# Cache pages laid four rows to a partition in a hybrid decoder step

### Which function is being tuned?

```python
k_past = cache_k[l][page_table].reshape(Bd, n_pages * PAGE_SIZE, SB_HEADS, SB_HEAD_DIM)
v_past = cache_v[l][page_table].reshape(Bd, n_pages * PAGE_SIZE, SB_HEADS, SB_HEAD_DIM)
o_sb = sb_decode(q, k, v, k_past, v_past, sb_bias[l])

def sb_decode(q, k_new, v_new, k_past, v_past, bias):
    ...
    z_past = jnp.einsum('bqhd,bkhd->bhqk', q, k_past).astype(jnp.float32)
    ...
    a = stick_breaking_weights(z, mask).astype(v_new.dtype)
    return (jnp.einsum('bhqk,bkhd->bqhd', a[..., :P], v_past)
            + jnp.einsum('bhqk,bkhd->bqhd', a[..., P:], v_new))

def stick_breaking_weights(z, mask):
    log_keep = jnp.where(mask, jax.nn.log_sigmoid(-z), 0.0)
    remain = lax.cumsum(log_keep, axis=z.ndim - 1, reverse=True)
    return jnp.exp(jnp.where(mask, z + remain, -jnp.inf))
```

### What does the change do?

A page of keys or values no longer spreads over all 128 partitions, one 2 KB row to each. It lies in 32 partitions, four consecutive rows (8 KB) to each, and the four pages of a unit lie one below the other. Piece `r` of a buffer now holds every fourth row of the unit, so the turned keys are written to columns `r, r+4, r+8, ...`, and the weights are read for turning with the same stride.

```diff
+KROWS = P // GP
...
                 for j, page in enumerate(numbers):
-                    sp.dma_start(kring[n % 3][:, j, :], a["cache_k"][0, bass.ds(page, 1)].rearrange("a s h d -> (a s) (h d)")
+                    sp.dma_start(flat(kring[n % 3])[KROWS * j:KROWS * j + KROWS, :],
+                                 a["cache_k"][0, bass.ds(page, 1)].rearrange("a (p r) h d -> (a p) (r h d)", r=GP)
                                  ).then_inc(S(f"cache_k_{n % 3}"), 16)
...
                 for j, page in enumerate(numbers):
-                    sp.dma_start(vring[:, n % 3, j, :], a["cache_v"][0, bass.ds(page, 1)].rearrange("a s h d -> (a s) (h d)")
+                    sp.dma_start(flat(vring[:, n % 3])[KROWS * j:KROWS * j + KROWS, :],
+                                 a["cache_v"][0, bass.ds(page, 1)].rearrange("a (p r) h d -> (a p) (r h d)", r=GP)
                                  ).then_inc(S(f"cache_v_{n % 3}"), 16)
...
-                    last = turn(ps[:, WB, P * j:P * j + P], d_e[:, P * j:P * j + P], ident[:, :])
+                    last = turn(ps[:, WB, P * j:P * j + P], d_e[:, j:512:GP], ident[:, :])
...
-                    fn(d_kt[:, n % 2, :, P * j:P * j + P], each(ps[:, TURN + j % 2, :], CT), ACT.Copy).then_inc(S("kT_act"), 1)
+                    fn(d_kt[:, n % 2, :, j:512:GP], each(ps[:, TURN + j % 2, :], CT), ACT.Copy).then_inc(S("kT_act"), 1)
...
-                    v.tensor_copy(d_kt[:, n % 2, :, P * j:P * j + P], each(ps[:, TURN + 1, :], CT)).then_inc(S("kT_dve"), 1)
+                    v.tensor_copy(d_kt[:, n % 2, :, j:512:GP], each(ps[:, TURN + 1, :], CT)).then_inc(S("kT_dve"), 1)
```

### Where does the old version spend its time?

How to read it: one execution, slowest core, us unless ns; L and a number is a source line. 1 busy time by engine, 2 the same in 40 slices (tenths; PEclk the granted TensorE clock), 3 DMA queues, 4 the chain that set the end, 5 groups by cost and what they waited for, 6 DMA issues and landing times.

```text
span 1596.8 us, 22276 instructions
## 1 busy us (share of the span) xinstructions
PE 1359.8 (85%) x8780; PEld 812.1 (51%) x8780; DVE 391.2 (25%) x691; ACT 353.0 (22%) x566; POOL 87.3 (5%) x144
## 2 busy tenths in 40 slices
PE   7999988987999999886699997969978887887880
PEld 5847444464666667554488883543333332333330
DVE  2013333343444454342011102341101110111013
ACT  2023232232545453663000001111000000000000
POOL 3000000002000000200000000010110100011000
PEclk9999998997999998998799998969989898998895
DMA  6113200005999998999671024057999999999944
GB/s 214 53 53 122 79 0 0 0 0 159 336 357 358 373 366 308 387 383 364 226 273 50 16 82 177 40 192 312 425 426 426 427 426 426 426 425 425 427 207 171
DMA packets 119639, 395.93 MB, mean 248 GB/s; under 512 B 17075, under 2 KB 25284, under 8 KB 107250
## 3 DMA queue, kind: packets, MB, share of 16 engines
q1 hardware_dynamic: 109506, 380.41, 61.4%
q0 software_dynamic: 5984, 11.18, 2.0%
q10 hardware_dynamic: 4048, 2.93, 0.6%
HBM read 386.06 MB, written 16.27 MB: 252 GB/s over the span
## 4 chain that ended last, share of the span: by engine, by line
PE 67%; SPq 9%; issue 8%; DVE 6%; DMA 5%; ACT 3%; ACTq 1%; DVEq 0%
PE ps L1087 15%; PE ps L928 7%; PE ps L1110 7%; PE ps L625 7%; PE ps L628 4%; SPq L356 4%; PE ps L931 4%; PE ps L751 4%; PE ps L986 3%; SPq L348 3%; DMA arena<-in_cache_k 3%; PE ps L762 2%; PE ps L680 2%; PE ps L684 1%; PE ps L784 1%
## 5 line engine op out<-in xcount | busy, mean ns | idle before, releaser
L1087 PE MATMUL ps<-arena 128*64 128x512 f32 x512 | 257.5, 662 | 75.4 <-issue 74.0
L1088 PE MATMUL ps<-arena 128*64 128x512 f32 x512 | 258.0, 663 | 0.0
L1087 PEld LDWEIGHTS ps<-arena 128*64 128x64 f32 x512 | 75.0, 152 | 221.6 <-issue 219.5
L751 PE MATMUL ps<-ident,arena 128*128 128x128 f32 x1024 | 148.2, 290 | 27.2 <-DMA arena<-in_cache_k 21.7
L751 PEld LDWEIGHTS ps<-ident,arena 128*128 128x128 f32 x1024 | 116.7, 147 | 96.8 <-issue 65.6
L1304 ACT ACTIVATE arena<-ps 128x512 f32<-128x512 f32 x192 | 108.4, 595 | 170.8 <-PE ps L751 170.7
L625 PE MATMUL ps<-mixers,arena 128*128 128x272 f32 x512 | 123.5, 404 | 0.5 <-DVE mixers L1448 0.5
L928 PE MATMUL ps<-mixers,arena 128*128 128x272 f32 x512 | 118.7, 393 | 0.0
L625 PEld LDWEIGHTS ps<-mixers,arena 128*128 128x128 f32 x512 | 99.9, 196 | 22.1 <-DVE mixers L1448 0.6
L928 PEld LDWEIGHTS ps<-mixers,arena 128*128 128x128 f32 x512 | 97.2, 190 | 20.2 <-issue 0.2
L628 PE MATMUL ps<-arena,mixers 128*128 128x512 f32 (+1 forms) x240 | 105.4, 594 | 0.0
(11 more groups left out here) (319 smaller groups left out, 1387.6 us busy)
## 6 DMA issues: line engine op xcount, KB each, us to landing
arena<-in_cache_k SPq DMA_DIRECT2D x256, 256.0 KB, 5.2
arena<-in_cache_v SPq DMA_DIRECT2D x256, 256.0 KB, 5.1
arena<-in_w_gate_exp SPq DMA_DIRECT2D x32, 2048.0 KB, 27.7
arena<-in_w_up_exp SPq DMA_DIRECT2D x32, 2048.0 KB, 32.1
arena<-in_w_down_exp SPq DMA_DIRECT2D x22, 2048.0 KB, 23.6
mixers<-in_w_down_exp SPq DMA_DIRECT2D x10, 2048.0 KB, 23.0
arena<-in_w_in SPq DMA_DIRECT2D x7, 2048.0 KB, 9.5
arena<-in_w_in SPq DMA_DIRECT2D x8, 1024.0 KB, 7.9
```

The source lines that it names most:

```text
L751: last = turn(ps[:, TURN + j % 2, P * c:P * c + P], kring[n % 3][:, j, P * c:P * c + P], ident[:, :])
L1087: mm(ps[0:BLK, 1 + u, :], own, wgv[w][:, k, :], start=k == 0, stop=k == KD - 1)
L1088: last = mm(ps[BLK:P, 1 + u, :], own, wuv[w][:, k, :], start=k == 0, stop=k == KD - 1)
```

### How long did it take before?

| | before |
|---|---|
| median of 3 runs | 1597.78 us |
| the profiled execution | 1598.59 us |
| its span in the trace | 1596.8 us |
| TensorE busy | 1359.8 us (85%) |
| VectorE busy | 391.2 us (25%) |
| ScalarE busy | 353.0 us (22%) |
| moved by DMA | 395.93 MB, mean 248 GB/s |
| granted TensorE clock, mean | 0.919 |

### What did the forecast say?

The prediction took the page loads to bind, with the path into a page's 32 partitions as the new limit: loads of 526 us instead of 374, 152 us more on the kernel before, gave 1750 us, between 1575 and 1855 us.

### What happened to the run time?

The kernel now needs 11.3% more time.

| | before | after |
|---|---|---|
| median | 1597.53 us (4 runs, 1594.39 to 1600.62) | 1777.41 us (4 runs, 1770.25 to 1783.57) |
| ratio to before, with 95% interval | | 1.1133 (1.11 to 1.1166) |
| span of the profiled execution | 1596.8 us | 1768.5 us |
| DMA packets under 8 KB | 107250 | 41714 |

The kernel became 11% slower, about 180 us. The page of the kernel after shows where: the DMA share and the rate in 40 slices, now of 44.2 us, and the chain that ended last.

What follows compares the result with a forecast made beforehand.

Steps and rivals of the forecast that it cites:

- the loads bind the stage: Page stage before: DMA engines busy 0.90 to 1.05 from 450 to 750 us, 134.2 MB taking 374 us at 359 GB/s; TensorE close behind.
- the way into the few partitions of a page becomes the limit: Page loads: a page writes 32 partitions instead of 128; if that halves the best rate to 213 GB/s, loads take 630 us.
- some engines run ahead to other pages: Page loads: some engines reach next pages, in other partitions, giving about 255 GB/s and 526 us.
- The size of the term: Page loads: 526 us at about 255 GB/s instead of 374 us, so 152 us more, all on the path.
- the strided copies fall into the wait: Page stage: strided copies and 64 strided transposes are small beside the loads' loss and hide while TensorE waits for pages.
- The other side, 1568 us,: Page stage: engines spread, loads reach 426 GB/s, 315 us; TensorE binds at 90% busy, some 30 us go; faster: chance 0.2.

### Why was the prediction right, and where it was off?

**The main cause.** The kernel is slower because each page now lands in one half of the partitions, and the DMA engines, which work on pages close to each other in the queue, get little more than half their best rate into it: 217 to 283 GB/s in the full slices (fortieths of the span) of the stage that loads the pages, against 308 to 387 before. With the same 8 KB pieces put on every fourth of the 128 partitions the kernel took 1627.51 us instead of 1777.41, so 149.9 us of the loss hang on the place alone.

**That the loads bind the stage** was right for the changed kernel. With the loads left as changed and the copies made plain again the time was 1778.74 us, and TensorE's wait for keys rose from 118.2 to 143.4 us. Of the kernel before it was only half right: there TensorE waited 21.7 us for keys, and slower copies alone, with the loads as before, cost 20 us, so the loads and the work on the pages bound that stage together.

**That the way into the few partitions of a page becomes the limit** was right, but the prediction put it down to their number, 32. The runs say it of the half: with each page over every second partition of 0 to 63 or of 64 to 127 the time was 1783.03 us, so a wider place within a half brought nothing. The slowest slice, 217 GB/s, is 0.51 of the 426 that the loads of the expert weights reach later, over all 128 partitions. The Trainium skill, in "SBUF — State Buffer" under "Door 1: The DMA port swizzle", says of the halves that partitions 0 to 31 and 0 to 63 reach the same 8 of 16 ports, which it puts at about 218 GB/s in the limit. The slowest slice agrees with that figure, and the other full slices lie above it, at up to 283; the 189 GB/s that the prediction quoted from there, for a transfer of 1 MiB, were lower than any full slice of the stage.

**That some engines run ahead to other pages**, so that the rate lies above the half, fits the traces. They hold 16 raises of a semaphore for each page; taken as one for each engine's share, they put the other 15 engines 1.5 pages ahead of the slowest in the mean. Where the mean lead was below one page the rate was 228 GB/s, where it was two pages or more, 272. But the next page often lies in the same half: the four pages that are loaded together lie two and two in the halves. With the pages issued in the order 0, 2, 1, 3, so that the halves alternate, the kernel took 1732.98 us, 44 less. With a mean lead of one to two pages the rate was 275 GB/s there and 248 in the changed kernel. That the lead makes the rate, and not the rate the lead, is argued from this and not shown by itself.

**The size of the term was off, and near by luck in part.** The prediction took 255 GB/s and 526 us for the loads, 152 us more than before; no row gave the 255, which was a guess above the half rate of 213. The twelve full slices gave 244 GB/s, and the stage from the first value load to the last went from 378.7 to 552.0 us, 173 more. The predicted 1750 us were 27 us short of 1777.41.

**That the strided copies fall into the wait** was right for this kernel: plain or strided, the time is the same. They were called small, and they are not: 595 ns became 1126 on ScalarE and 691 became 1139 on VectorE, which is 92 and 29 us in all.

**The other side, 1568 us,** found no support in the runs. It held that, if the loads reached their full rate, the long pieces and TensorE's busy share would set the end. It left out that TensorE would then wait for the slower copies. With the strided copies alone, and the loads as before, the kernel took 1617.02 us, 20 us more than before; with strided copies and each page on every fourth partition, 1627.51. And long pieces had less to give: four packets of 2 KB take 4 x 84 = 336 ns, one of 8 KB takes 309, 8% less. Long pieces at full rate with plain copies were not run.

### What carries over to other kernels?

A longer piece is no gain if it narrows the place where a transfer lands: look at which partitions the transfers in flight write together. What helped most here was to spread each page over all 128 partitions, one in four (149.9 us less than in 32 neighbours); to let neighbours in the queue alternate between the halves gave 44 us. A DMA share near 1 does not say that the engines move what they can (1.03 stood beside 228 and beside 375 GB/s); read it beside the rate of the best stage, here 426 GB/s. And price a slower operation twice, once where it hides behind the bound and once where that bound is lifted: the strided copies cost nothing that shows beside the slow loads, and 20 us beside the fast ones.

### What did the runs show of the hardware?

- Writes into SBUF with a step of four float32 (16 bytes) from PSUM slowed ScalarE's 128x512 copy from 595 to 1126 ns and VectorE's from 691 to 1139. TensorE's load of a 128x128 tile out of SBUF, read with the same step, went from 141 to 206 ns in the mean.
- A page load with a step of two or four partitions took SyncE 466 and 472 ns to issue, against 316 in the changed kernel and 333 before.
- In windows of 50 us from 450 to 750 us the granted clock of TensorE lay at 0.90 to 1.00 before and at 0.79 to 0.91 after, where TensorE was busy for 35 to 46 us of 50 and waited for pages; with each page on every fourth partition it was 1.00 from 450 to 550 us. The values are means of stretches at full and at half clock. The transposes' mean of 331 instead of 290 ns goes with the lower clock; what that cost was not tested.
- The time of an 8 KB packet in the page stage was 309 ns in the median with each page on every fourth of the 128 partitions, and 515 to 572 ns in the four kernels with each page in one half.
